# Attention inputs: LayerNorm of the convolution branch, keys and queries in a new order, with work moved between VectorE and ScalarE

**Profiler page.** The page is one execution under the profiler, slowest core; times in us unless marked ns, Lnnn a source line. Parts: engine busy times, 40 slices in busy tenths (PEclk is TensorE's granted clock), DMA queues, the critical chain, the costliest instruction groups (busy, mean ns, idle before and its releaser), DMA issues. The chain is left out here.

```text
span 3666.3 us, 34481 instructions
## 1 busy us (share of the span) xinstructions
PE 3052.3 (83%) x9132; PEld 1633.1 (45%) x9132; DVE 2069.1 (56%) x4887; ACT 996.3 (27%) x2926; POOL 1067.2 (29%) x820
## 2 busy tenths in 40 slices
PE   7799998777777777777778997777777899988998
PEld 5454443232332332232245863223322667774776
DVE  5858724767677767677647126676675342214223
ACT  1240022333333333333323112333332310014100
POOL 0000002555555555555520004555555000000000
PEclk9899999999999999999999999999999999998999
DMA  6106625999999999999951338999999434431343
GB/s 256 69 16 253 264 95 226 421 422 422 421 422 422 422 421 422 422 416 422 422 227 47 115 122 370 422 422 421 422 422 422 199 135 155 155 138 64 140 153 115
DMA packets 133022, 1037.41 MB, mean 283 GB/s; under 512 B 14768, under 2 KB 14896, under 8 KB 16304
## 3 DMA queue, kind: packets, MB, share of 16 engines
q0 software_dynamic: 110592, 805.36, 52.9%
q1 hardware_dynamic: 22320, 230.70, 16.5%
HBM read 1034.95 MB, written 1.05 MB: 283 GB/s over the span
## 5 line engine op out<-in xcount | busy, mean ns | idle before, releaser
L991 PE MATMUL wide<-arena 128*128 128x512 f32 x2304 | 1073.3, 609 | 353.9 <-ACT arena L1371 353.9
L1554 POOL DMA_INDIRECT arena<-in_uv_tab,arena x576 | 786.6, 1366 | 643.7 <-PE wide L991 545.3
L2048 DVE CUSTOM_DVE_ANT_0 arena<-arena,xn 128x1024 f32<-128x1024 f32 x576 | 704.1, 1224 | 383.5 <-DMA arena<-in_uv_tab,arena 370.9
L991 PEld LDWEIGHTS wide<-arena 128*128 128x128 f32 x2304 | 418.1, 191 | 980.6 <-ACT arena L1371 560.8
L991 PE MATMUL wide<-hT_b,arena 128*128 128x512 f32 x768 | 356.8, 608 | 120.7 <-ACT arena L1371 120.7
L1362 ACT ACTIVATE arena<-arena 128x2 f32<-128x2 f32 x384 | 78.7, 205 | 1219.1 <-DVE arena L2048 1219.1
L1086 PE MATMUL ring<-hT_b,wbuf 128*128 128x256 f32 x1536 | 342.2, 382 | 2.4 <-ACT hT_b L1385 2.4
L1554 POOL DMA_INDIRECT hT_b<-in_uv_tab,arena x192 | 258.1, 1344 | 227.3 <-PE wide L991 180.0
L1086 PEld LDWEIGHTS ring<-hT_b,wbuf 128*128 128x128 f32 x1536 | 294.4, 192 | 61.2 <-issue 23.2
L2048 DVE CUSTOM_DVE_ANT_0 hT_b<-hT_b,xn 128x1024 f32<-128x1024 f32 x192 | 235.0, 1224 | 149.5 <-DMA hT_b<-in_uv_tab,arena 149.4
L991 PEld LDWEIGHTS wide<-hT_b,arena 128*128 128x128 f32 x768 | 138.9, 190 | 338.4 <-ACT arena L1371 199.4
(11 more groups left out here) (270 smaller groups left out, 3049.8 us busy)
## 6 DMA issues: line engine op xcount, KB each, us to landing
wbuf<-in_w_ffn SPq DMA_DIRECT2D x48, 1536.0 KB, 6.2
wbuf<-in_w_mod_rows SPq DMA_DIRECT2D x44, 1024.0 KB, 4.9
wbuf<-in_w_m SPq DMA_DIRECT2D x16, 2048.0 KB, 8.9
arena<-in_uv_tab,arena POOLq DMA_INDIRECT x576, 12.5
wbuf<-in_w_out SPq DMA_DIRECT2D x4, 2048.0 KB, 8.9
wbuf<-in_w_query SPq DMA_DIRECT2D x4, 2048.0 KB, 7.6
wbuf<-in_lru_in SPq DMA_DIRECT2D x4, 2048.0 KB, 12.0
wbuf<-in_w_a SPq DMA_DIRECT2D x4, 1344.0 KB, 11.7
```

The source lines that it names most:

```text
L991: last = mm(wbank(g)[:, h * 512:(h + 1) * 512], dg[:, k % SLOTS, :], uv[k % SLOTS][:, D + h * 512:D + (h + 1) * 512], start=False, stop=False,
L1554: nc.gpsimd.indirect_dma_start(uv[k % SLOTS], None, w["uv_tab"], bass.IndirectOffsetOnAxis(ap=ixf[:, par, k:k + 1], axis=0))\
L2048: V.tensor_tensor_reduce(u, u, xn[:, t, :], 1.0, 0.0, ALU.mult, ALU.add, dots[:, par, k:k + 1]).then_inc(dot_done, 1)
```

**Starting point.**

- time, median of 3 runs: 3667.14 us (3666.29 to 3671.6)
- profiled execution: 3668.14 us, span 3666.3 us
- TensorE matmul (PE) busy: 3052.3 us, 83% of the span
- VectorE (DVE) busy: 2069.1 us, 56%
- ScalarE (ACT) busy: 996.3 us, 27%
- mean granted TensorE clock: 0.98 of full speed

**Reference program.**

```python
def mla_q(cq, lp, rope):
    q = (rmsnorm(cq, lp['g_cq']) @ lp['w_uq']).reshape(b, t, MLA_HEADS, QK_HEAD)   # 8 heads of 96
    q = rmsnorm(q, lp['g_qn'])
    if rope is not None:   # the last 32 channels of each head
        q = jnp.concatenate([q[..., :QK_NOPE], apply_axial_rope(q[..., QK_NOPE:], *rope)], axis=-1)
    return q

def mla_kv(z, lp, rope):
    ckv, kr = jnp.split(z, [KV_LORA], axis=-1)
    kv = (rmsnorm(ckv, lp['g_ckv']) @ lp['w_ukv']).reshape(b, t, MLA_HEADS, QK_NOPE + V_HEAD)
    k_nope, v = kv[..., :QK_NOPE], kv[..., QK_NOPE:]
    k_rope = jnp.broadcast_to(kr[:, :, None, :], (b, t, MLA_HEADS, QK_ROPE))
    k = rmsnorm(jnp.concatenate([k_nope, k_rope], axis=-1), lp['g_kn'])
    if rope is not None:
        k = jnp.concatenate([k[..., :QK_NOPE], apply_axial_rope(k[..., QK_NOPE:], *rope)], axis=-1)
    return k, v

def conformer_conv(z, lp):
    a, g = jnp.split(z, 2, axis=-1)
    u = a * jax.nn.sigmoid(g)
    u = lax.conv_general_dilated(u, lp['w_dw'], ...) + lp['b_dw']      # 31 taps, per channel
    return jax.nn.silu(layernorm(u, lp['g_cln'], lp['b_cln']))
```

**Change tried.**

- The LayerNorm transposes go ahead of the latent transposes, two tiles to a bank; ScalarE instead of VectorE scales them, with a bias of minus mean over deviation. The transposes back (`cv_b`) stand between the key and the query projection, and Silu stands ahead of the query copies on ScalarE.
- ScalarE instead of VectorE copies the Fourier results (`fT`).
- VectorE rotates the shared key part ahead of the projections, and multiplies cosine and sine by the query gain once, so that a query tile is rotated in four operations. Tiles without rotation are multiplied by the gain.
- The keys' root is taken by itself, and keys are normalised before the queries are looked at. ScalarE squares the query tiles; VectorE rotates each tile and sums its squares. The queries' root and reciprocal come after the first head's columns.

The diff, with the body of the old rotation and unchanged lines left out:

```diff
             s.fn_f.append(ring.take())
+        s.cv_t = ring.take(s.sets)
         s.lat_k = ring.take()
         s.lat_q = ring.take(2)
+        s.cv_b = ring.take(2)
         s.uk = item("w_uk", l, 0, 2560, "third", 0)
...
         s.uk.release = ("wide", s.q + s.n - 1)
-        s.cv_t = ring.take(s.n)
-        s.cv_b = ring.take(2)
...
         hss, hr, krs = tiny(64), tiny(64), tiny(4)
-        cst, cmv, cr = tiny(24), tiny(8), tiny(4)
+        cst, cmv, cr, cb = tiny(24), tiny(8), tiny(4), tiny(4)
         nmax, nms, rsum, rinv = tiny(4), tiny(4), tiny(4), tiny(4)
...
         rtmp = sgc[:, 0, 0:256]
+        flat = xn[:, :, :].rearrange("p a b -> p (a b)")
+        cosq = flat[:, 0:2 * ROPE].rearrange("p (t c) -> p t c", t=2)
+        sinq = flat[:, 2 * ROPE:4 * ROPE].rearrange("p (t c) -> p t c", t=2)
+        sqq = flat[:, D:D + 4 * HEADS * QKH].rearrange("p (t c) -> p t c", t=4)
         krot = c(4 * ROPE).rearrange("p (b c) -> p b c", b=4)
...
         stat_ready = sem("stat_ready")
+        cr_ready = sem("cr_ready")
         kn_ready = sem("kn_ready")
+        sq_ready = sem("sq_ready")
         qn_ready = sem("qn_ready")
...
         for l in range(LAYERS):
-            for k in ("norm1", "lat", "heads", "conv", "norm2"):
+            for k in ("norm1", "lat", "conv", "keys", "heads", "norm2"):
                 STD[k, l] = n_std.take(2 if k in ("norm1", "norm2") else 1) + 1
...
         for l in range(LAYERS):
-            for k in ("heads", "conv"):
+            for k in ("conv", "keys", "heads"):
                 STAT[k, l] = n_stat.take() + 1
...
+                pe.wait_ge(conv_done, 2 * l + 2)
+                for st in range(s.sets):
+                    g = s.cv_t + st
+                    claim(g)
+                    for tt in range(2):
+                        for cc in range(2):
+                            last = transpose(bank(g)[:, tt * CC + cc * P:tt * CC + (cc + 1) * P],
+                                             cacc[:, cc, st, tt * P:(tt + 1) * P])
+                    last.then_inc(ring_full[g % RING], 1)
                 pe.wait_ge(lat_ready, 4 * l + 4)
...
                     last.then_inc(wide_full[g % WIDE], 1)
+                for st in range(s.sets):
+                    taken(pe, s.cv_t + st)
+                for cc in range(2):
+                    g = s.cv_b + cc
+                    claim(g)
+                    for t in range(n):
+                        last = transpose(bank(g)[:, t * P:(t + 1) * P], cn[:, t, cc * P:(cc + 1) * P])
+                    last.then_inc(ring_full[g % RING], 1)
                 taken(pe, s.lat_q)
...
-                pe.wait_ge(conv_done, 2 * l + 2)
-                for t in range(n):
-                    g = s.cv_t + t
-                    claim(g)
-                    for cc in range(2):
-                        last = transpose(bank(g)[:, cc * P:(cc + 1) * P],
-                                         cacc[:, cc, t // 2, (t % 2) * P:(t % 2 + 1) * P])
-                    last.then_inc(ring_full[g % RING], 1)
-                for t in range(n):
-                    taken(pe, s.cv_t + t)
-                for cc in range(2):
-                    g = s.cv_b + cc
-                    claim(g)
-                    for t in range(n):
-                        last = transpose(bank(g)[:, t * P:(t + 1) * P], cn[:, t, cc * P:(cc + 1) * P])
-                    last.then_inc(ring_full[g % RING], 1)
...
                     A(fy[:, i % 2, :], bank(g)[:, :], ACT.Copy).then_inc(ring_free[g % RING], 1)
+                    g = s.fn_f[i]
+                    filled(act, g)
+                    A(fT[:, i % 2, (i // 2) * SEQ:(i // 2 + 1) * SEQ], bank(g)[:, 0:SEQ], ACT.Copy)\
+                        .then_inc(ring_free[g % RING], 1)
+                act.wait_ge(stat_ready, STAT["conv", l])
+                A(cr[:, 0:n], cmv3[:, 0:n, 1], ACT.Sqrt, bias=K("eps")).then_inc(std_ready, 1)
+                act.wait_ge(cr_ready, l + 1)
+                for t in range(n):
+                    g = s.cv_t + t // 2
+                    ins = A(cn[:, t, :], bank(g)[:, (t % 2) * CC:(t % 2 + 1) * CC], ACT.Identity,
+                            scale=cr[:, t:t + 1], bias=cb[:, t:t + 1])
+                    if t % 2:
+                        ins.then_inc(ring_free[g % RING], 1)
                 for t in range(4):
...
                     A(kq[:, t, :, 0:NOPE], src[:, :, 0:NOPE], ACT.Copy).then_inc(wide_free[g % WIDE], 1)
-                for t in range(n):
-                    g = s.q + t
-                    wfilled(act, g)
-                    A(kq[:, 4 + t, :, :].rearrange("p (a h) d -> p a (h d)", a=2),
-                      wbank(g)[:, :].rearrange("p (a c) -> p a c", a=2)[:, :, 0:384], ACT.Copy)\
-                        .then_inc(wide_free[g % WIDE], 1)
-                act.wait_ge(stat_ready, STAT["heads", l])
-                A(hss[:, 0:32 + 8 * n], hss[:, 0:32 + 8 * n], ACT.Sqrt, scale=1.0 / QKH, bias=K("eps"))\
-                    .then_inc(std_ready, 1)
-                act.wait_ge(stat_ready, STAT["conv", l])
-                A(cr[:, 0:n], cmv3[:, 0:n, 1], ACT.Sqrt, bias=K("eps")).then_inc(std_ready, 1)
                 for cc in range(2):
...
                       bias=C("b_cln", 2 * l + cc)).then_inc(ring_free[g % RING], 1)
+                act.wait_ge(stat_ready, STAT["keys", l])
+                A(hss[:, 0:32], hss[:, 0:32], ACT.Sqrt, scale=1.0 / QKH, bias=K("eps")).then_inc(std_ready, 1)
+                for t in range(n):
+                    g = s.q + t
+                    wfilled(act, g)
+                    halves = wbank(g)[:, :].rearrange("p (a c) -> p a c", a=2)[:, :, 0:384]
+                    A(kq[:, 4 + t, :, :].rearrange("p (a h) d -> p a (h d)", a=2), halves, ACT.Copy)\
+                        .then_inc(wide_free[g % WIDE], 1)
+                    wtaken(act, g)
+                    A(sqq[:, t, :], kq[:, 4 + t, :, :].rearrange("p h d -> p (h d)"), ACT.Square)\
+                        .then_inc(sq_ready, 1)
+                act.wait_ge(stat_ready, STAT["heads", l])
+                A(hss[:, 32:32 + 8 * n], hss[:, 32:32 + 8 * n], ACT.Sqrt, scale=1.0 / QKH, bias=K("eps"))\
+                    .then_inc(std_ready, 1)
...
                     ins.then_inc(lat_ready, 1)
-                for i in range(2 * s.sets):
-                    g = s.fn_f[i]
+                gq, gk = 2 * l * QKH + NOPE, (2 * l + 1) * QKH + NOPE
+                def halves(ap):
+                    return ap.rearrange("p (a b c) -> p a b c", a=2, b=2)
+                for t in range(2):
+                    sn, cs = K("sin", t * ROPE, (t + 1) * ROPE), K("cos", t * ROPE, (t + 1) * ROPE)
+                    v = did(V.tensor_tensor(cosq[:, t, :], cs, hrow[:, gq:gq + ROPE], ALU.mult))
+                    for o in range(2):
+                        v = did(V.tensor_tensor(halves(sinq[:, t, :])[:, :, o, :], halves(sn)[:, :, o, :],
+                                                halves(hrow[:, gq:gq + ROPE])[:, :, 1 - o, :], ALU.mult))
+                for b in range(4):
+                    src = kvq[:, b, KVL:KVR]
+                    need(did(V.tensor_tensor_reduce(ktmp, src, src, 1.0, 0.0, ALU.mult, ALU.add, krs[:, b:b + 1])))
+                    v = did(V.tensor_tensor(krot[:, b, :], src, hrow[:, gk:gk + ROPE], ALU.mult))
+                    need(v)
+                    if b < 2:
+                        sn, cs = K("sin", b * ROPE, (b + 1) * ROPE), K("cos", b * ROPE, (b + 1) * ROPE)
+                        for o in range(2):
+                            v = did(V.tensor_tensor(halves(ktmp)[:, :, o, :], halves(krot[:, b, :])[:, :, 1 - o, :],
+                                                    halves(sn)[:, :, o, :], ALU.mult))
+                        need(v)
+                        need(did(V.tensor_tensor(krot[:, b, :], krot[:, b, :], cs, ALU.mult)))
+                        need(did(V.tensor_tensor(krot[:, b, :], krot[:, b, :], ktmp, ALU.add)))
+                def turn_query(t):
+                    q = kq[:, 4 + t, :, NOPE:QKH]
+                    if t >= 2:
+                        V.tensor_tensor(q, q, bc(hrow[:, gq:gq + ROPE], 1, [P, HEADS, ROPE]), ALU.mult)\
+                            .then_inc(qn_ready, 1)
+                        return
+                    z = q.rearrange("p h (a b c) -> p h a b c", a=2, b=2)
+                    tv = rtmp.rearrange("p (h a b c) -> p h a b c", h=HEADS, a=2, b=2)
+                    for o in range(2):
+                        v = did(V.tensor_tensor(tv[:, :, :, o, :], z[:, :, :, 1 - o, :],
+                                                bc(halves(sinq[:, t, :])[:, :, o, :], 1, [P, HEADS, 2, 8]), ALU.mult))
+                    need(v)
+                    need(did(V.tensor_tensor(q, q, bc(cosq[:, t, :], 1, [P, HEADS, ROPE]), ALU.mult)))
+                    V.tensor_tensor(q, q, rtmp.rearrange("p (h c) -> p h c", h=HEADS), ALU.add).then_inc(qn_ready, 1)
+                    dve.wait_ge(qn_ready, (l and L[0].n) + t + 1)
```

(71 more changed lines are left out.)

**Outcome.** New time over old: 0.9976, so close to no change.

The changed kernel takes 3659.64 us (median of 7 runs, 3653.86 to 3665.46) against 3667.54 us before (7 runs, 3666.29 to 3671.6). The ratio is 0.9976, 95% interval 0.9967 to 0.9985: 7.9 us less, between 5.5 and 12.1 us. The profiled execution took 3659.64 us, with a span of 3657.7 us.

The account below looks back on a forecast made before the run. VectorE was taken as the bound ahead of the attention, with nothing overlapping it. Savings of 5.9 us in layer 0 and 4.0 us in layer 1 sum to 9.9 us, less a little for TensorE's clock: 3657.7 us, range 3651 to 3665.

Parts of the forecast that it names:

- The sum: Chain ahead of the attention: 5.9 us earlier in layer 0 and 4.0 us in layer 1, 9.9 us together.
- the first key matmul: Layer 0, TensorE behind the bank wait: put at about 141.1 us instead of 137.44.
- the end of the keys: Layer 0, VectorE: reciprocal and key multiplications take until 158.2 us.
- the head transposes: Layer 0, behind the query tiles: at about 165.2 us, 5.9 us earlier.
- The two new waits: Layer 0: bank wait delays first key matmul to 141.1 us; Silu's two 1.28 us table loads put root at 153.9.
- The step that did not hold: VectorE relieved: key rotation (3.3 us) moved into its Fourier wait, LayerNorm scaling (1.9 us, layer 0) taken by ScalarE.
- key rotation: VectorE, 3.3 us ahead of the key squares: moves into its wait for the Fourier stage.
- the LayerNorm scaling: Layer 0, 1.9 us in VectorE's chain ahead of the keys: ScalarE takes it.
- Two terms that were mis-sized: Layer 0: key squares from 144.1 us; query tiles at 2.6 us rotated and 1.4 us short.
- a lower clock in both layers together: TensorE in the interrupted projections: a little taken off the 9.9 us sum.
- a short one: Layer 0, VectorE behind the keys: two short query tiles at 1.4 us, the last without its sum.
- The rival in the prediction: Bank wait, table loads, half-clock projections delay query copies: VectorE waits per tile, some 12 us, 3669 us; no separate chance.

**Why the prediction was right, and where a step of it was not.**

The prediction was 3657.7 us with a range of 3651 to 3665 us, and faster; measured were 3659.64 us, against 3667.54 us before.

**Main cause.** Ahead of the attention of both layers, VectorE worked almost without a gap, and everything behind waited for its last key multiplication. The change takes work out of that chain: the stretch from the last DFT matmul to the first head transposes falls from 35.4 to 29.9 us in layer 0 and from 27.3 to 22.9 us in layer 1, 9.9 us together. The largest part is that ScalarE squares the query tiles: with these squares back on VectorE alone the stretch is 33.8 and 24.9 us, so 5.9 of the 9.9 us are theirs, and the kernel took 3668.45 us beside 3671.02 us of the kernel before on the same chip. The other 4.0 us are what is left of moving the LayerNorm out of the chain's tail, shortening the rotations and the rest of the change, after two new waits; that is read from the rows, and no run splits them further. In layer 0 the rows balance: before, 18.2 us stood between the key sums and the first key multiplication (149.03 to 167.26); now 2.9 us stand there (152.56 to 155.46), 6.3 us pass behind the keys for the queries (159.21 to 165.55), and the key squares begin 9.9 instead of 6.2 us after the last DFT matmul.

**The sum.** The prediction worked out 5.9 us for layer 0 and 4.0 us for layer 1; measured were 5.5 and 4.4 us. It had placed the first key matmul at 141.1 us (measured 141.36), the end of the keys at 158.2 (159.2) and the head transposes at 165.2 (165.55).

**The two new waits were foreseen, at about their price.** The second latent query transpose waits for a bank that the LayerNorm tiles hold: with that transpose issued two key tiles later, layer 0 is 2.8 us shorter and layer 1, where no bank is missing, 0.2 us longer. Silu and two table loads ahead of the keys' root delay it. The prediction left 2.7 us between the last key square's sum and the root; VectorE waited 2.52 us in layer 0. With Silu behind the queries, the layers are 2.3 and 1.65 us shorter, and the kernel took 3657.60 us beside 3671.02 us of the kernel before. The two savings overlap: with the bank wait gone, VectorE waits only 1.26 us for the root, and with Silu moved away 0.45 us of that wait are left. So an estimate from these waits is 3.6 us for both together in layer 0, and with layer 1 some 5 us that the change as it stands gives back; no run tried both.

**The step that did not hold.** Among what relieves VectorE, the prediction named 3.3 us of key rotation per layer, moved into a free wait, and the LayerNorm scaling (1.9 us in layer 0), taken over by ScalarE. Neither has a term of its own in the sum, and neither is worth anything where the change leaves it: with the rotation put back to its old place the stretch is 29.95 and 22.8 us, and with the scaling on VectorE again, but early, 29.8 and 22.9 us, each within 0.15 us of the changed kernel. The new order leaves VectorE idle just where this work would fall: in layer 0 for 1.60 us ahead of the second latent query copy, 3.17 us ahead of the first key square and 2.52 us ahead of the keys' root; in layer 1 the late rotation starts the key squares 1.0 us later, and a wait of 2.09 us for the root shrinks to 1.00. The net times came out near in the main because the prediction followed the clock along the new chain, wait by wait, and did not add up what had been moved.

**Two terms that were mis-sized, and partly cancelled.** The key squares of layer 0 were expected at 144.1 us and began at 145.53. The first key matmuls behind the bank wait run at half clock (granted 0.50): from the first of them to ScalarE's copy of the tile it took 3.05 us (141.36 to 144.41), against 1.99 us before (137.44 to 139.43):

```profile
139.43 0.60 ACT L1259 ACTIVATE arena<-wide 128x512 f32<-128x512 f32 x1 [4.57 <-PE wide L805]
```

This alone is 1.1 us. In the profiles of all five kernels that keep this wait, the changed one and four with one part altered, the 16 key matmuls of layer 0 take 8.0 to 8.5 us, against 7.1 us before. The prediction had taken off some 0.5 us for a lower clock in both layers together. On the other side it booked 2.6 us for a rotated query tile and 1.4 us for a short one, and they took 2.3 and 1.2 us. So the keys ended 1.0 us late and the query tiles gave 0.7 us back: that layer 0 came within 0.4 us is in part luck.

**From 9.9 to 7.9 us.** The time fell by 0.24%, with an interval of 0.15 to 0.33%. In the profiled executions the lead is 11.0 us at the first heads of layer 1 and 8.6 us at the end. Outside the changed stretches 2.3 us were won ahead of layer 1, where the granted clock is 0.90 before and 0.97 after the change, and 1.6 us were lost in the last feed-forward, where the same 968 matmuls take 252.0 and 253.7 us; the 1.5 us lost behind the heads of layer 0 stay open. The interval of the ratio, 5.5 to 12.1 us, holds the 9.9 us, so the times alone do not tell the two sums apart. The rival in the prediction, query copies so late that VectorE waits for each tile, did not come about: between the keys and the last query sum VectorE never idles, in either layer.

**What to carry to other kernels.**

Count a move not by the work that leaves an engine but by the waits that are left on it: once the chain has a wait, work up to its length moved into it or out of it is free, and a move can be worth nothing (the 1.9 us of scaling) or all of its length (each query square of 0.95 us). When stages are reordered, look at which buffers change hands in the new order and which tables are switched ahead of a root: here one bank and one Silu took back several microseconds. For a gain of a fifth of a per cent, measure the stretch between two fixed instructions in the traces; the total moves by as much for other reasons: the seven runs of the changed kernel alone lie 11.6 us apart.

**What the runs showed of the hardware.**

- Equal matmuls at either clock. In the profile of the changed kernel the four 512-wide DFT matmuls of layer 0 at 123.63 us took 3.34 us, the same four one round later 1.88 us; in the kernel with the squares on VectorE the first four, too, took 1.88 us. In both, TensorE had waited 2.51 us ahead of the two pairs of DFT matmuls just before them. The stretches, in the view by stretch, of the changed kernel:

```profile
123.60:127.00 3.40, 3.38 (x5) 1.01 (x3) 3.40 (x7) 0.38 (x1) 0.00 (x0) 0.56 0.01 2
141.30:143.40 2.10, 2.10 (x5) 1.07 (x4) 0.75 (x1) 0.01 (x1) 0.00 (x0) 0.50 0.00 0
145.00:149.00 4.00, 4.00 (x11) 1.77 (x10) 3.22 (x6) 2.67 (x6) 0.00 (x0) 1.00 0.00 0
```

  and of the kernel with the squares on VectorE:

```profile
122.90:124.80 1.90, 1.89 (x5) 0.57 (x3) 1.90 (x4) 0.38 (x1) 0.00 (x0) 1.00 0.00 0
```

  A granted clock of 0.50 is 1.2 GHz, 1.00 is 2.4 GHz; the second stretch follows the 2.66 us in which TensorE waited for the bank. The spell at the DFT matmuls is there in one execution and absent in another, and costs 1.5 us where it falls.

- A table switch cost its load and no more. Silu ends at 153.41 us, the load starts at 153.42 and takes 1.28 us, and the root starts at 154.72 us, 1.31 us behind Silu. The Trainium skill ("ScalarE: Activation LUTs", "What ACT_TABLE_LOAD costs") gives about 1283 ns for the load and about 1380 ns for a drain, some 2.66 us for a switch. The load agrees; the drain does not show here, so the measured 1.31 us is what counts.
